# Hybrid encoder trunk: the work behind attention in 256-token pieces, in two overlapping turns spread evenly over attention

**Profile.** How to read it: one execution, slowest core, us unless ns; L and a number is a source line. 1 busy time by engine, 2 the same in 40 slices (tenths; PEclk the granted TensorE clock), 3 DMA queues, 4 the chain that set the end, 5 groups by cost and what they waited for, 6 DMA issues and landing times.

```text
span 5022.2 us, 67007 instructions; the slowest of 8 cores (4985.1 to 5022.2 us)
## 1 busy us (share of the span) xinstructions
PE 3984.9 (79%) x23606; PEld 1969.4 (39%) x23606; DVE 1972.6 (39%) x2728; ACT 1895.7 (38%) x3318; POOL 1193.9 (24%) x1121
## 2 busy tenths in 40 slices
PE   6999365656777767279999996677777289999998
PEld 3554121111112212046666664233333046666666
DVE  2333354555445443413232322466666312232322
ACT  2333132345566655013232222455565313232233
POOL 1000023322422333311211112134535511211112
PEclk8999677788888888589999998789989689999999
DMA  9343801101101103561111115221135451111111
GB/s 175 114 129 125 120 22 41 39 5 41 42 3 42 36 1 63 63 108 49 45 39 57 39 54 92 64 70 43 43 84 84 86 80 37 53 39 58 39 42 37
DMA packets 269852, 301.21 MB, mean 60 GB/s; under 512 B 23116, under 2 KB 202456, under 8 KB 269528
## 3 DMA queue, kind: packets, MB, share of 16 engines
q0 software_dynamic: 135312, 86.92, 13.5%
q1 hardware_dynamic: 134216, 209.99, 13.0%
HBM read 270.15 MB, written 113.65 MB: 76 GB/s over the span
## 4 chain that ended last, share of the span: by engine, by line
PE 62%; issue 12%; DVE 10%; DMA 6%; POOL 5%; ACT 4%; SPq 0%; DVEq 0%; POOLq 0%; another core or an unknown queue 0%; ACTq 0%
PE ps L440 37%; PE ps L704 12%; POOL big L1477 3%; PE ps L591 2%; PE ps L573 2%; DMA big<-x 2%; DVE big L1319 2%; POOL big L1459 2%; PE ps L593 1%; DVE big L1305 1%; PE ps L786 1%; DMA x<-big 1%; PE ps L578 1%; DMA big<-win 1%; ACT big L945 1%
## 5 line engine op out<-in xcount | busy, mean ns | idle before, releaser
L440 PE MATMUL ps<-big 128*128 128x384 bf16 (+4 forms) x12360 | 2207.3, 338 | 225.9 <-DMA big<-x 106.1
L440 PEld LDWEIGHTS ps<-big 128*128 128x128 bf16 x12360 | 1168.0, 99 | 1226.6 <-issue 344.9
L1468 POOL TENSOR_TENSOR big<-big 128x512 f32<-128x512 f32 (+3 forms) x406 | 474.4, 1168 | 2027.5 <-DVE big L1090 2026.5
L945 ACT ACTIVATE big<-ps,big 128x512 bf16<-128x512 f32 (+3 forms) x1152 | 662.0, 667 | 509.6 <-PE ps L578 416.4
L1343 DVE TENSOR_TENSOR big<-ps,big 128x384 bf16<-128x384 f32 (+1 forms) x484 | 266.8, 551 | 928.1 <-PE ps L440 886.0
L704 PE MATMUL ps<-big 128*128 128x384 bf16 (+1 forms) x3872 | 623.4, 324 | 0.0
L1090 DVE SCALAR_TENSOR_TENSOR big<-big,ps 128x512 f32<-128x512 f32 (+3 forms) x464 | 274.4, 601 | 830.5 <-PE ps L704 521.8
L992 ACT ACTIVATE big<-ps 128x384 f32<-128x384 f32 (+1 forms) x484 | 234.7, 485 | 724.3 <-PE ps L440 722.8
L839 ACT ACTIVATE big<-big 128x384 f32<-128x384 f32 (+3 forms) x320 | 172.9, 549 | 828.7 <-DVE big L1090 632.1
L704 PEld LDWEIGHTS ps<-big 128*128 128x128 bf16 x3872 | 378.9, 98 | 240.9
L1477 POOL TENSOR_TENSOR big<-big 128x512 f32<-128x512 f32 (+3 forms) x406 | 460.3, 1134 | 0.6 <-ACT big L839 0.6
(11 more groups left out here) (199 smaller groups left out, 3033.2 us busy)
## 6 DMA issues: line engine op xcount, KB each, us to landing
x<-big SPq DMA_DIRECT2D x24, 2048.0 KB, 8.6
big<-x SPq DMA_DIRECT2D x16, 2048.0 KB, 10.0
big<-x SPq DMA_DIRECT2D x20, 1536.0 KB, 7.8
big<-xp SPq DMA_DIRECT2D x32, 512.0 KB, 7.9
yp<-big SPq DMA_DIRECT2D x64, 256.0 KB, 2.2
big<-x POOLq DMA_DIRECT2D x20, 768.0 KB, 7.3
x<-big SPq DMA_DIRECT2D x10, 1536.0 KB, 6.0
big<-fg POOLq DMA_DIRECT2D x22, 512.0 KB, 28.9
```

The lines of the kernel that those rows point to most:

```text
L440: i = mm(out, lhsT=lhs(kc), rhs=rhs(kc), start=(kc == first), stop=(kc == last))
L945: run(out=Pb[g % 4][:, e_, qlo:512], in_=bank(('s', g, e_))[:, qlo:512], func=AF.Exp, bias=biasb[t % 2][:, b, h:h + 1], scale=0.125).then_ ...
L1468: tt(out=(N.sbf if m == 7 else N.sacc)[:, 0:n], in0=(x[:, 0, 0:n] if m == 1 else N.sacc[:, 0:n]), in1=x[:, m, 0:n], op=ALU.add).then_inc(* ...
```

**Timings so far.**

| | before |
|---|---|
| median of 3 runs | 5018.6 us |
| lowest run | 5016.7 us |
| the profiled execution's own time | 5023.8 us |
| its span (core 1) | 5022.2 us |
| mean granted clock, die 0 / die 1 | 0.889 / 0.889 |
| busy: TensorE / VectorE / ScalarE / GpSimd | 79% / 39% / 38% / 24% |

**Task.**

```python
# layer 0, token mixer
q, k, v, logf, pre, bg = even_projections(yp, w_in_even[e], b_forget[e])
att = fox_attention_prompt(q, k, v, logf)        # causal, 8 heads x 64, decay from logf
conv = bg * causal_short_conv(hist, conv_w[e])   # 512 channels
mix_p = jnp.concatenate([att, conv], axis=-1) @ w_out_even[e]
...
# every residual: x <- LN(alpha * x + f(x)), in float32
yp = post_norm(yp, mix_p, ln_g[layer, 0], ln_b[layer, 0])
mk, mv = memory_kv(mem_prompt, mem_w_k[layer], mem_w_v[layer])   # 256 memory tokens
yp = post_norm(yp, memory_attention(yp, mk, mv, mem_w_q[layer], mem_w_o[layer]), ...)  # 4 heads x 128
yp = post_norm(yp, swiglu(yp, ...), ...)
```

**Modification.** The work behind attention is cut into 17 pieces: the sample tokens and 16 of 256 tokens. A piece's stages have places in units of a turn, (576 - 18)/15 = 37.2 steps; piece u begins at step 18 + 37.2 u. Its first turn holds the output projection and first norm, its second the memory attention and second norm, so the second turn of a piece overlaps the first of the next. The last piece of tile t begins long after tile t is done, hence attention's output goes to DRAM (`cs`) and comes back with the convolution's (`lc`). Behind the last attention step are left: the second turn of piece 14, and pieces 15 and 16.

With it: three x tiles of 256 tokens in place of one of 512; products of 256 columns, two of which share a bank and are read by one instruction; bank 6 for the first turn, bank 7 for the second; the norm cut into stages with places of their own (`st`, `sub`, `rs`, `mul`, `aff`, `xb`); GpSimd squares and adds two chunks of 256 at once; a reciprocal buffer of its own for memory attention.

```diff
--- before.py
+++ after.py
@@ -104,54 +104,49 @@
 STGIDX = {k: i for i, k in enumerate(STGSEQ)}
 
 
-def fill_of(t):
-
-    out = []
-    for m in range(8):
-        out += [(('wo', t, m, 0), 4, 10 if (t == SMP and m == 0) else 0), (('wo', t, m, 1), 4, 0)]
-    out += [(('st', t, 0), 2, 3), (('ap', t, 0), 0, 0)]
+
+PIECES = [(4096, 64, SMP)] + [(t * 512 + j * 256, 256, t) for t in range(NTILE) for j in range(2)]
+
+
+def piece_stages(u):
+
+
+    out = [(('lx', u), -0.60)]
+    for m in range(4):
+        out += [(('wo', u, m, q), 0.02 + 0.13 * m + 0.03 * q) for q in range(4)]
+    out += [(('st', u, 0), 0.62), (('sub', u, 0, 0), 0.64), (('rs', u, 0), 0.66), (('sub', u, 0, 1), 0.66), (('mul', u, 0, 0), 0.72),
+            (('mul', u, 0, 1), 0.75), (('aff', u, 0, 0), 0.78), (('xb', u, 0), 0.79), (('aff', u, 0, 1), 0.82), (('xb', u, 1), 0.83)]
+    for m in range(2):
+        out += [(('mq', u, m, q), 1.0 + 0.07 * m + 0.015 * q) for q in range(4)]
     for h in range(4):
-        out += [(('mq', t, h, 0), 4, 11 if h == 0 else 0), (('mq', t, h, 1), 4, 0)]
-    for h in range(4):
-        out += [(('sm', t, h), 2, 2 if h == 0 else 4), (('om', t, h), 4, 4)]
-    for m in range(8):
-        out.append((('mo', t, m), 4, 4 if m == 0 else 0))
-    out += [(('st', t, 1), 2, 3), (('ap', t, 1), 0, 0), (('sp', t), 0, 0)]
+        out += [(('sm', u, h), 1.17 + 0.12 * h), (('om', u, h), 1.23 + 0.12 * h)]
+    for m in range(4):
+        out += [(('mo', u, m, q), 1.67 + 0.05 * m + 0.02 * q) for q in range(2)]
+    out += [(('st', u, 1), 1.92), (('sub', u, 1, 0), 1.94), (('rs', u, 1), 1.96), (('sub', u, 1, 1), 1.96), (('mul', u, 1, 0), 2.02),
+            (('mul', u, 1, 1), 2.05), (('aff', u, 1, 0), 2.08), (('aff', u, 1, 1), 2.11), (('sp', u), 2.13)]
     return out
 
 
-def spread(pieces, n):
-
-    n = n - 9
-    gaps = sum(p[2] for p in pieces)
-    work = sum(p[1] for p in pieces)
-    gscale = min(1.0, 0.6 * n / max(gaps, 1))
-    left = n - gaps * gscale
-    at, pos = {}, 0.0
-    for stage, w, g in pieces:
-        pos += g * gscale
-        at.setdefault(6 + min(int(pos), n - 1), []).append(stage)
-        pos += w * left / work
-    return at
-
-
 def attention_order():
 
     steps = [(t, c, b) for t in range(NTILE) for c in range(4) for b in range(4 * t + 4)]
+    n = len(steps)
+    turn = (n - 18) / 15.0
+    begin = [18 + turn * u for u in range(len(PIECES))]
+    for u, (_, _, t) in enumerate(PIECES):
+        assert t == SMP or u >= 15 or begin[u] >= 8 * (t + 1) * (t + 2) + 7
+    places = {}
+    for u in range(len(PIECES)):
+        for k, (stage, at) in enumerate(piece_stages(u)):
+            places.setdefault(max(18 if u < 3 else 0, int(begin[u] + at * turn)), []).append((begin[u] + at * turn, u, k, stage))
+    for u, (_, _, t) in enumerate(PIECES[1:15], 1):
+        at = max(begin[u] - 0.5 * turn, 8 * (t + 1) * (t + 2) + 4)
+        places.setdefault(int(at), []).append((at, u, 0, ('lc', u)))
     out = [('bias', 0), ('aug', 0, 0), ('aug', 0, 1), ('aug', 0, 2), ('aug', 0, 3)]
-    out += [('qt', 0, c) for c in range(4)] + [('cv', 0), ('x', 0)]
-    places, n0 = {}, 0
+    out += [('qt', 0, c) for c in range(4)]
     for g, (t, c, b) in enumerate(steps):
-        if c == 0 and b == 0:
-            n0 = g
-            pieces = fill_of(t - 1) if t > 0 else []
-            if t == 7:
-                pieces = pieces + fill_of(SMP)
-            places = spread(pieces, 16 * (t + 1))
-            if t == 1:
-                out += [('mem', 'T', 0)] + [('mem', p, l) for l in range(2) for p in ('k', 'v')] + [('mem', 's', 0)]
-            if t + 1 < NTILE:
-                out.append(('cv', t + 1))
+        if b == 0 and c == 0 and t == 1:
+            out += [('mem', 'T', 0)] + [('mem', p, l) for l in range(2) for p in ('k', 'v')] + [('mem', 's', 0)]
         if b == 0 and c == 1 and t + 1 < NTILE:
             out.append(('bias', t + 1))
         if b == 0 and c > 0 and t + 1 < NTILE:
@@ -159,14 +154,14 @@
         if b == 0 and c == 0 and t > 0:
             out += [('qt', t, 3), ('aug', t, 3)]
         out.append(('S', g))
-        for stage in places.get(g - n0, ()):
-            out.append(stage)
-            if stage[0] == 'sp':
-                out.append(('x', stage[1] + 1 if stage[1] < 6 else SMP if stage[1] == 6 else 7))
+        out += [p[3] for p in sorted(places.pop(g, []))]
         if g >= 2:
             out.append(('PV', g - 2))
-    out += [('PV', len(steps) - 2), ('PV', len(steps) - 1), ('free',)]
-    out += [p[0] for p in fill_of(7)]
+            if steps[g - 2][1] == 3 and steps[g - 2][2] == 4 * steps[g - 2][0] + 3:
+                out.append(('cs', steps[g - 2][0]))
+    out += [('PV', n - 2), ('PV', n - 1), ('cs', 7), ('lc', 15), ('lc', 16), ('free',)]
+    for g in sorted(places):
+        out += [p[3] for p in sorted(places[g])]
     return steps, out
 
...
-        mst = view(147840, (2, 1024), BF16)
+        norm1 = Norm((None, view(98560, (2, 256), F32)), view(100608, (512,), F32), view(102656, (512,), F32),
+                     view(104704, (512,), BF16), view(105728, (512,), BF16), view(106752, (256,), F32), view(107776, (256,), F32),
+                     view(108800, (256,), F32))
+        catL = [view(109824 + i * 4096, (8, 256), BF16) for i in range(2)]
+        xbo = view(118016, (8, 256), BF16)
+        xTp = [view(122880 + i * 8192, (8, 256), F32) for i in range(3)]
+        mst = view(131072, (2, 1024), BF16); kms = view(135168, (2, 512), BF16)
+        mst_out = [view(139264 + i * 2048, (512,), F32) for i in range(4)]
+        catA = [view(147456 + i * 4096, (4, 512), BF16) for i in range(2)]
         Pb = [view(156032 + i * 2048, (2, 512), BF16) for i in range(4)]
         aug = view(164224, (4, 384), BF16)
         QT = view(167296, (4, 512), BF16)
-        QM = view(171392, (4, 512), BF16); OM = view(175488, (4, 512), BF16)
-        memT = view(171392, (8, 256), BF16)
-        memX = [view(175488, (4, 256), BF16), view(177536, (2, 512), BF16)]
...
                     last.then_inc(*pe.done(('pv', g)))
                 elif kind == 'wo':
-                    _, t, m, part = it
-                    n = cols_of(t)[1]
-                    if part == 0:
-                        ps = rotate(FILL, ('proj', (t, 0, 0), m), ('dve', ('res', (t, 0, 0), m)))
+                    _, u, m, q = it
+                    _, n, t = PIECES[u]
+                    if q == 0:
+                        pw = claim(6, ('proj', (u, 0, 0), m), ('dve', ('res', (u, 0, 0), m)))
                         pe.wait_ge('wt2', ('wout0', 0))
                         if t == SMP:
                             pe.wait_ge('dve', ('scat', 7))
                             pe.wait_ge('dve', ('bg', t, 3))
                         else:
-                            pe.wait_ge('dve', ('cat', t, 3))
-                            pe.wait_ge(f'cv{t % 2}', t)
-                    src = catS if t == SMP else cat[t % 2]
-                    last = chain(ps[:, 0:n], range(4 * part, 4 * part + 4), lambda kc: wout0[:, kc, m * 128:(m + 1) * 128], lambda kc: src[:, kc, 0:n], 0, 7)
-                    if part == 1:
-                        last.then_inc(*pe.done(('proj', (t, 0, 0), m)))
+                            pe.wait_ge(f'cl{u % 2}', ('cv', u))
+                    src = catS if t == SMP else catL[u % 2]
+                    ch, k0 = 2 * m + q // 2, 4 * (q % 2)
+                    last = chain(pw[:, (q // 2) * n:(q // 2 + 1) * n], range(k0, k0 + 4), lambda kc: wout0[:, kc, ch * 128:(ch + 1) * 128], lambda kc: src[:, kc, 0:n], 0, 7)
+                    if q == 3:
+                        last.then_inc(*pe.done(('proj', (u, 0, 0), m)))
                 elif kind == 'st':
-                    _, t, k = it
-                    moments((t, 0, k), cols_of(t)[1], norm1, FILL)
+                    _, u, k = it
+                    n = PIECES[u][1]
+                    ln = (u, 0, k)
+                    ps = claim(6 + k, ('mom', ln), ('dve', ('var', ln)))
+                    pe.wait_ge('pool', ('sum', ln))
+                    for j, src in enumerate((norm1.sbf, norm1.qbf)):
+                        for half in range(2):
+                            last = mm(ps[:, j * n:(j + 1) * n], lhsT=inv_b[:, :], rhs=src[:, half * n:(half + 1) * n], start=(half == 0), stop=(half == 1))
+                    last.then_inc(*pe.done(('st', ln)))
                 elif kind == 'mq':
-                    _, t, h, part = it
-                    n = cols_of(t)[1]
-                    if part == 0:
...
-                    pd = rotate(FILL, ('dm', t, h), ('dve', ('om', t, h)))
+                    ps = claim(7, ('om', u, h), ('dve', ('om', u, h)))
+                    pe.wait_ge('act', ('pm', u, h))
                     for mb in range(2):
-                        pe.wait_ge('act', ('pm', t, h, mb))
-                        pm = PM[(h % 2) * 2 + mb][:, 0:n]
```

(196 more changed lines are left out.)

103 lines of the change are left out of this document (38 added, 65 removed).

**After the run.** Change in run time: -4.2%.

| | before | changed |
|---|---|---|
| runs compared | 5016.7 and 5018.6 us | median 4807.6 us (4802.0 to 4809.1) |
| ratio | | 0.9579, interval 0.9551 to 0.9607 |
| the profiled execution's own time / its span | 5023.8 / 5022.2 us | 4802.0 / 4800.5 us |
| mean granted clock of the profiled core | 0.889 | 0.909 |
| attention: first to last start of a row-sum product | 1420 us (556.2 to 1976.5) | 1157 us (557.3 to 1713.8) |

The change made the kernel 4.2% faster. Attention gave 264 us, the tail took 43 back, and nothing moved elsewhere. Some executions of every kernel ran with a lower granted clock on one die or both, and they are left out of every comparison of totals.

What follows compares the result with a forecast made beforehand. Latency bounds attention, no engine being full; half to two thirds of 380 us should go, and a little of the tail: 5019 - 210 - 10 = about 4800 us, range 4690 to 4925.

Steps and rivals of the forecast that it cites:

- No engine was full, latency bound: Attention, 700 to 1977 us: TensorE busy 872 us, ScalarE 674, VectorE 620, GpSimd 368, so latency binds.
- the two waits that the prediction read as the sign of it: In attention, GpSimd's sums wait 790 us for residuals, and exponentials 377 us for scores behind fill in TensorE's queue.
- Even density as a main term: In attention, fill dense early and absent late becomes 15 equal turns of about 37 steps, two pieces overlapped in each.
- The size of attention's gain: Attention, 560 to 1977 us: half to two thirds of 380 us expected, 210 us off.
- The floor of 985 + 50 us: Attention with TensorE kept fed: 755 us of steps and 230 of fill, plus about 50 for memory keys and weights.
- the expected share: Attention: only half to two thirds of 380 us, given VectorE near 65% busy, its shared queue and single banks.
- The loss that was feared from a single bank for each turn: In attention's fill, banks 6 and 7 each serve one turn without a second bank, which limits the gain; no separate size.
- The tail: After attention, 188 us before the next stage's matmuls: two and a half pieces as three half-length turns, about 10 us off.
- The trip of attention's output through DRAM: Attention's round trip lies ahead of its use, except once at the end, some 8 us.
- The way to the other side: VectorE's queue and single banks stall scores about 7 us more at each of 33 turn halves: 5060 us; slower 0.04.

**Why the prediction was right: idle time of TensorE, and how much of it goes.**

The changed kernel takes 4807.6 us against 5018.6, ratio 0.9579 with an interval of 0.9551 to 0.9607. The prediction said 4800 us: 210 less from attention, and 10 less from the tail, the stretch between attention's last product and the first matmul of the feed-forward network. Attention gave 264 us, and the tail took 43.

**The main cause.** The work behind attention stands in the same in-order list as attention itself. Where one of its products came too early, TensorE stood still, and attention behind it. Over attention TensorE was busy 946 us before and 947 after, and idle 471 and 207; that difference is the gain of attention (1420 to 1157 us). Two waits fell by 252 us together: that of the norm's moments (the products that form mean and mean square) for GpSimd's sums, 138 to 36 us, and that of attention's product with V for VectorE's masks and its copies out of PSUM, 215 to 65 us. Without the two overlapped turns nothing is left of this gain: with every piece's distances shrunk until it was done within one turn, at the same work per turn, the kernel took 5099 us, 291 more than the changed one and 1.5% more than before. How distance becomes time was shown by moving the moments' products alone, from 4.5 and 3 steps behind the last projection to about 1: their wait grew by 109 us, TensorE's idle time by 90, its busy time by 29 at a granted clock of 0.86 in place of 0.90, and attention by 113. The other way round, the kernel before with only this distance widened took 4977.8 us, 41 less, though its moments' wait fell by 59 us: in its single turn another gap had to shrink, and that wait grew by 39. For the second of the two large waits the evidence is thinner. With the norm's six stages put back into one block attention took 72 us longer; 35 of them are attention's product waiting for masks and copies behind that block, 21 the scores waiting for exponentials.

The Trainium skill's page "PSUM — Partial Sum Buffer", in its section on engine and sequencer instructions, says that the queues of VectorE, ScalarE and GpSimd are strict FIFO and that matmuls start and complete in program order. The 90 us that TensorE stood idle longer, when nothing but the moments' products and their readers came earlier, agree with that.

**No engine was full, latency bound: right.** From 560 to 1714 us VectorE is busy 748 us of 1154, 65%, as the prediction had it. But the two waits that the prediction read as the sign of it were not the ones that gave the time: GpSimd's for residuals fell only from 790 to 613 us and the exponentials' for scores only from 377 to 334, while attention gained 264. The time shows in TensorE's own waits.

**Even density as a main term: too large a share.** The prediction named density first (dense early, absent late) and equal turns as what the change moves. With turns of 14 to 58 steps in place of 37 for all, and everything else kept, the kernel took 4844 us, only 37 more. The prediction named overlap in the same sentence and did not part the two; overlap was the larger by far. The parts can't be added: undone one at a time, overlap, the norm's spreading and evenness cost 290, 72 and 37 us of attention, 399 in all, more than the 264 that the whole change gave. And the 37 us are the price of uneven turns in the new form; what even turns would bring in the old one was not measured.

**The size of attention's gain: 210 said, 264 measured.** The floor of 985 + 50 us for a TensorE kept fed left 380 us to win, of which half to two thirds was expected; 264 is 69%. The floor was too high: among other things it counts a step of attention by its whole time where there was little other work, idle time included, and TensorE was in truth busy only 946 us. Of its 471 idle us the change took 264, 56%, so the expected share was met, and what it was taken of had been put too small. The loss that was feared from a single bank for each turn is real but small: 75 us of waits for residuals in 49 times, 1.5 us each, against 15 us in 7 times before.

**The tail: the step that missed.** It was said to gain 10 us and lost 43 (188 to 231). Two things were undersized. The trip of attention's output through DRAM was put at 8 us and held the tail for 33, from 1714 to 1747: the store took 11.6 us and the load 15.3, beside the feed-forward network's weights, whose loads start at the same moment. Even in the middle of attention, store and load took 3.8 and 7.0 to 7.8 us, more than 8 together. The second turn of the last piece but two, which needed nothing of the trip, stood almost whole behind the first product that waited for it. With the last tile's output read from SBUF instead the tail took 210 us and the kernel 4783. The other half of the loss, 22 us, stayed in that run. It goes with the three dependent turns of some 55 us: they took 167 us in all for two and a half pieces, where one tile of 512 tokens had taken 154 to its last affine part. These 53 us and the 54 more from attention nearly cancel, and it is by this luck that the total came within 8 us.

**The way to the other side** (single banks and VectorE's queue stalling each of 33 turn halves by 7 us more, 5060 us) did not come: no wait of TensorE for VectorE was longer than 4.2 us. Its sum does not come out either: 33 times 7 us on the forecast of 4800 is 5031. A time on that side, 5099 us, was measured only without the overlap, and there the largest wait was another, the moments' for GpSimd's sums (123 us).

**Open.** Whether half-size pieces help by themselves, in the kernel before and with its longer turns, was not tried; without overlap, in turns of 37 steps, the form with them was slower than before. How much the granted clock's rise from 0.82 to 0.90 over attention gave by itself was not separated either: it rose as TensorE's idle share fell from 33% to 18%, and TensorE's busy time did not fall.

**What to carry to other kernels.**

When fill work shares in-order queues with a main loop, read the main engine's waits by stage, and compare the distance in steps between a stage and the one that needs it with the latency of the chain between them. One distance cut by 2 to 3 steps cost 113 us here; turns of uneven length cost only 37. Here the room for distances came from interleaving two pieces at different phases, so look for buffers that allow this before balancing densities; then look at the end of the loop, where there is nothing to hide behind, and keep round trips and other loads' bursts out of it.

**What the runs showed of the hardware that was not expected.**

- The same store of attention's output (512 KB) took 3.8 us in the middle of attention, where the DMA engines were 13% busy, and 11.6 us in the tail beside the weights' loads; a 256 KB load took 7.0 to 7.8 us in the middle of attention and 12.0 to 20.2 in the tail. The issues (issue, KB each, median us to landing), from 700 to 1700 us and then from 1714 to 1745 us:

```profile
big<-at_d SPq DMA_DIRECT2D x13, 256.0 KB, 7.0
big<-cv_d SPq DMA_DIRECT2D x13, 256.0 KB, 7.8
at_d<-big SPq DMA_DIRECT2D x5, 512.0 KB, 3.8
```

```profile
at_d<-big SPq DMA_DIRECT2D x1, 512.0 KB, 11.6
big<-at_d SPq DMA_DIRECT2D x2, 256.0 KB, 12.0
big<-cv_d SPq DMA_DIRECT2D x2, 256.0 KB, 20.2
```

The weights come by GpSimd's queue, these by SyncE's. The Trainium skill's page "Trainium Kernel Development and Optimization", in its section on key constraints, says that both run on the same 16 DMA engines and interleave; times 1.7 to 3.1 times as long agree. During the store in the tail the weights' loads were the only other transfers. The loads stood four in a row there and two in attention, and how much of their longer time comes from that was not separated.

- Halving the products' width did not halve their time. Among the projections' matmuls within attention (and the memory keys' and values'), the 960 of 512 columns before were busy 241.7 us, 252 ns each; the 1792 of 256 columns after were busy 270.9 us, 151 ns each, or 0.60 of it, although the granted clock was higher (0.90 against 0.82). In all these products took 33 us more (260 and 293 us), and yet TensorE's busy time stayed at 946 and 947 us, as the other matmuls took less at the higher clock (the four lines of attention's own products, added up, 893 and 877 us). (Line, engine, operation, form, times; us busy, mean ns of one, overlaps included; us idle before them; before, then changed.)

```profile
L440 PE MATMUL ps<-big 128*128 128x512 bf16 x960 | 241.7, 390 | 46.8 <-POOL big L1543 22.8 <-DVE big L1090 15.5 <-DVE big L1321 8.4
```

```profile
L437 PE MATMUL ps<-big 128*128 128x256 bf16 x1792 | 270.9, 288 | 86.9 <-DVE big L1304 65.8 <-DMA big<-mk 11.2 <-DVE big L1334 5.7
```
